# Two layers of a streaming encoder on eight cores: a new order of layer 0 and of layer 1's groups, weights stored by partition, and attention scores as pairs of 64-row matmuls

## The chip, the cores and the metric

One Trainium2 chip, all 8 cores. Each core runs the same program on its own data: two prompt streams of 2048 frames and one running stream of 16 frames. A core has TensorE (PE), VectorE (DVE), ScalarE (ACT), GpSimd (POOL) and SyncE (SP), which work from queues of their own and meet at semaphores. The metric is device time of the slowest core in microseconds.

## The reference

```python
# layer 0
z = rmsnorm(x) @ w_in0                       # -> q, k, v, g_a, u_b, v_b, g_b, 512 wide each
s_c = q_c . k_c / 8 + t5_bias, c = 0, 1      # two maps of 64 dimensions per head, 4 heads
p_c = softmax(where(key_chunk <= query_chunk, s_c, -inf))
o = rmsnorm((p_0 - lam * p_1) @ v) * 0.8
out_a = o * silu(g_a)
zv = layernorm(gelu(v_b)); out_b = gelu(u_b) * (tril(w_s) @ zv + b_s) * silu(g_b)
x = x + concat(out_a, out_b) @ w_out0
# layer 1
a, b, g = split(rmsnorm(x) @ w_in1)          # 1024 wide each
u = a * sigmoid(b)
c = depthwise_conv31(concat(state, u)) + b_dw
x = x + (silu(layernorm(c)) * silu(g)) @ w_out1
y = rmsnorm(x)
```

The new keys and values, the last 30 rows of u of each stream, and zv of the running stream are outputs too. The running stream attends to 2048 cached keys and values.

## The kernel before

All engines walk one list, `work_order()` (L95), and each emits what it has to do for a piece. So the order of that list is the order of every queue.

**Layer 0** goes through 33 tiles of 128 frames; tile 4 is the running stream (SAMPLE). Tiles 0 to 16 without 4 are stream 0, the rest stream 1. A tile of a prompt has 1 to 16 blocks of 128 keys (`blocks_of`). The loop over n lays out the attention of tile n (QK scores, PV, POST, each for 4 heads) and spreads beside it, by a table of costs (`spread`), the projections of tile n+1 and the closing work of tile n-1:

- X loads a tile of x into xg, A0 makes its norm (ACT square, POOL power, DVE scaling into xs), A0b transposes xs and DVE writes xnT (L883). xnT is one buffer, so it is written only when the last projection (G3) of the tile before is done.
- K, Q (transposed, L588), V, G0 to G3 (L570) are the projections. They, G4 and the two O alternate between the PSUM banks pA and pB. ACT copies K and V into T, DVE casts them into KT and VA, SyncE stores them.
- G2 is v_b: ACT copy and square, two POOL operations (L1139, L1141), tanh (G2b), sums (G2c: DVE L959, L961, POOL L1144 to L1152), normalisation (G2d, DVE L969), gain and offset on POOL (L1156, L1158), and on DVE under G3 the cast into ZVB (L1088). G1 is u_b, in the same way, into ZU (G1b). G0 and G3 are the gates: ACT tanh into T[:, 4], DVE into SGA and SGB.
- G4 multiplies ZVB by the mixing matrix, G4b (DVE L978) adds b_s and multiplies by ZU into T[:, 4], POOL (L1164) makes the right half of om. FIN and FINb make the left half. OT transposes om into oT, O multiplies by w_out0 in two halves (L678), DVE adds to xg, SyncE stores it to x_scr.

Scores of a chunk of up to four key blocks come in halves of two blocks: bank columns are (block, map, query). The queries lie in qT with zeros: map 0's 64 rows filled for c = 0, map 1's for c = 1, so that one matmul over 128 rows and 256 columns gives both maps of a block (L645). The bias of the last two blocks is a matmul of the identity with BT (L642), added in the bank. Banks pS0, pS1 and pM take turns. ACT writes the exponentials to PT (L804).

**Start.** GpSimd issues the seven parts of w_in0 (L1095) and w_out0, SyncE 21 small loads, among them the convolution state (scf, L1253) and the old rows of c1s (L1254), and then the next tiles of x (L1265). SETB, SETN, SETW and SETC build bias and constants; SETC also writes the zero columns ahead of each stream in u_scr. CACHE loads the cached keys and values beside tile 0, W1 the larger part of w_in1 beside tile 5.

**Layer 1** works on groups: eight of four tiles (512 columns), and last the running stream's 16 columns. A step is a group and one of 8 channel blocks: PB, PA, PG project (L692), u goes to u_scr (L1304) and comes back as U4 in four shifted copies (L1316), CV is the convolution in four column groups of the array (L703), ST sums for the layer norm. Two groups later in the list stand P2S, P2A, P2B, P2C (layer norm and gate), TL (w_out1, L732) and TF (last norm). TRU transposes the last rows of u. CV stands two steps behind its projection. N1 (POOL load of x1n, ACT, POOL, DVE) and NB (transposes) prepare the next group. PREP, at the last tile, loads w1b and builds all 32 parts of the convolution weights cw on GpSimd (L1196) ahead of the first N1. PASS2 waits for all of layer 0, then GpSimd loads w_out1.

## Time and profile before

| | us |
|---|---|
| median of 3 runs | 2013.88 (2013.82 to 2014.1) |
| profiled execution | 2015.03 |
| its span on the slowest core | 2013.5 (cores: 1995.2 to 2013.5) |

| engine | busy us | share of the span | instructions |
|---|---|---|---|
| PE (matmul) | 1595.9 | 79% | 13224 |
| PE weight loads | 905.8 | 45% | 13224 |
| DVE | 919.0 | 46% | 1891 |
| ACT | 901.4 | 45% | 1850 |
| POOL | 599.4 | 30% | 831 |

"Granted clock" is the share of 2.4 GHz that TensorE got. Matmuls overlap in the array, so a group of n ends one full duration after its last start, not after n durations. An operation's idle time before it, with what ended it, stands in brackets or behind "waited for".

### The profile page before, as it was taken

The numbers are of one execution on the slowest core, as the hardware profiler recorded it, in microseconds if no ns is written. First come the engines' busy times: TensorE is split into PE (matmuls) and PEld (weight loads), VectorE is DVE, ScalarE is ACT, GpSimd is POOL, SyncE is SP. The second block draws the span as 40 slices with busy tenths as digits, with TensorE's granted clock in tenths as the row PEclk, the third lists the DMA queues.
The fourth block names the chain that finished last, engine by engine and source line by source line (L and its number), as shares of the span: only waits on it lengthen the run. The fifth ranks groups of instructions, "written<-read, shape, count | busy, mean of one in ns | idle before, by whom it ended". The sixth has DMA issues, their size and how long they took to land.

```text
span 2013.5 us, 39320 instructions; the slowest of 8 cores (1995.2 to 2013.5 us)
## 1 busy us (share of the span) xinstructions
PE 1595.9 (79%) x13224; PEld 905.8 (45%) x13224; DVE 919.0 (46%) x1891; ACT 901.4 (45%) x1850; POOL 599.4 (30%) x831
## 2 busy tenths in 40 slices
PE   1366877788889877788898846999898998999844
PEld 1243554566666444455666633444343443344321
DVE  0244453545453545545454552253645445354352
ACT  0133433565757443555666631452543435344332
POOL 2144452544443444544434461110111111010000
PEclk7678997999999889999999968999999999999867
DMA  8935117111111111111111035444444545445321
GB/s 124 164 64 75 56 37 150 36 64 36 62 33 64 33 64 45 51 64 33 64 51 46 33 77 122 126 126 134 126 141 132 141 136 148 127 123 156 93 63 54
DMA packets 132942, 174.74 MB, mean 87 GB/s; under 512 B 29326, under 2 KB 106814, under 8 KB 132746
## 3 DMA queue, kind: packets, MB, share of 16 engines
q1 hardware_dynamic: 96794, 115.92, 19.9%
q0 software_dynamic: 35952, 56.32, 13.8%
q8 instruction: 110, 1.80, 0.4%
q14 instruction: 86, 0.70, 0.1%
HBM read 133.48 MB, written 60.79 MB: 96 GB/s over the span
## 4 chain that ended last, share of the span: by engine, by line
PE 51%; DVE 12%; issue 11%; POOL 10%; DMA 7%; ACT 5%; SPq 2%; DVEq 1%; ACTq 0%; POOLq 0%
PE pM L732 6%; PE pS L703 6%; PE pB L570 5%; PE pS L692 5%; PE pA L692 4%; PE pB L692 4%; PE pO L666 3%; PE pB L588 3%; DMA x1n<-x_scr 3%; PE pA L570 3%; PE pA L678 3%; PE pS L645 2%; POOL T L1141 2%; PE pA L588 2%; DVE T L978 2%
## 5 line engine op out<-in xcount | busy, mean ns | idle before, releaser
L570 PE MATMUL pB<-w,xnT 128*128 128x512 bf16 x1040 | 255.8, 390 | 49.3 <-ACT T L786 21.0
L804 ACT ACTIVATE PT<-pS 128x512 bf16<-128x512 f32 (+2 forms) x390 | 213.5, 572 | 67.4 <-PE pS L645 66.8
L678 PE MATMUL pA<-wo,oT 128*128 128x512 bf16 x512 | 143.4, 431 | 86.7 <-DVE T L978 85.6
L732 PE MATMUL pM<-wo,yb 128*128 128x512 bf16 (+1 forms) x528 | 141.4, 416 | 49.7 <-DVE yb L1062 30.0
L570 PEld LDWEIGHTS pB<-w,xnT 128*128 128x128 bf16 x1040 | 98.9, 100 | 154.5 <-issue 65.4
L703 PE MATMUL pS<-U,cw 128*32 128x512 bf16 (+1 forms) x2304 | 137.5, 382 | 23.9 <-ACT ysq L844 14.8
L666 PE MATMUL pO<-VA,PT 128*128 128x130 bf16 x2176 | 149.8, 224 | 1.0 <-DVE T L996 1.0
L666 PEld LDWEIGHTS pO<-VA,PT 128*128 128x128 bf16 x2176 | 139.4, 101 | 5.6 <-issue 1.6
L645 PE MATMUL pS<-qT,KT 128*128 128x256 bf16 x726 | 135.0, 281 | 7.0 <-ACT PT L804 6.8
L804 ACT ACTIVATE PT<-pM 128x512 bf16<-128x512 f32 (+1 forms) x194 | 111.6, 575 | 50.1 <-PE pM L645 49.8
L1231 POOL TENSOR_SCALAR stt<-stt 128x1 f32<-128x1 f32 (+1 forms) x33 | 6.2, 189 | 399.3 <-ACT junk L866 399.3
L678 PEld LDWEIGHTS pA<-wo,oT 128*128 128x128 bf16 x512 | 51.6, 106 | 157.2 <-issue 120.7
L772 ACT ACTIVATE T<-pB 128x512 f32<-128x512 f32 x64 | 38.2, 597 | 181.9 <-POOL om L1164 119.5
L692 PE MATMUL pS<-XN,w1a 128*128 128x512 bf16 (+1 forms) x432 | 97.3, 368 | 22.2 <-ACT SG L837 22.2
L732 PEld LDWEIGHTS pM<-wo,yb 128*128 128x128 bf16 (+1 forms) x528 | 52.3, 103 | 123.5 <-issue 74.4
L588 PE MATMUL pB<-xnT,w 128*128 128x128 bf16 x1024 | 69.6, 232 | 45.1 <-DVE xnT L883 44.6
L877 DVE TENSOR_SCALAR xs<-xg,stt 128x1024 bf16<-128x1024 f32 x33 | 24.9, 753 | 169.1 <-POOL stt L1118 169.1
L703 PEld LDWEIGHTS pS<-U,cw 128*32 128x32 bf16 x2304 | 54.5, 102 | 102.1 <-issue 64.5
L1075 DVE TENSOR_TENSOR xt<-xt,pM 128x512 f32<-128x512 f32 (+1 forms) x66 | 45.2, 685 | 116.3 <-PE pM L732 116.0
L692 PE MATMUL pA<-XN,w1a 128*128 128x512 bf16 (+1 forms) x432 | 94.7, 361 | 0.0
L692 PE MATMUL pB<-XN,w1a 128*128 128x512 bf16 (+1 forms) x432 | 92.8, 356 | 0.9 <-DVE u L1038 0.8
L1168 POOL TENSOR_SCALAR stt<-stt 128x4 f32<-128x4 f32 x33 | 6.5, 198 | 288.1 <-ACT xs L813 288.1
(188 smaller groups left out, 3205.0 us busy)
## 6 DMA issues: line engine op xcount, KB each, us to landing
U<-u_scr SPq DMA_DIRECT2D x256, 135.0 KB, 3.0
x_scr<-xg SPq DMA_DIRECT2D x33, 512.0 KB, 2.6
x1n<-x_scr POOLq DMA_DIRECT2D x33, 512.0 KB, 5.2
xg<-x SPq DMA_DIRECT2D x32, 512.0 KB, 4.3
xt<-x_scr POOLq DMA_DIRECT2D x32, 512.0 KB, 5.5
y<-xt SPq DMA_DIRECT2D x32, 512.0 KB, 3.3
ko<-T SPq DMA_DIRECT2D x32, 256.0 KB, 4.7
vo<-T SPq DMA_DIRECT2D x32, 256.0 KB, 4.7
```

Source lines behind the costliest of these rows:

```text
L570: mm = pe.matmul(bank[b][:, :], xnT[:, dt, :], w0[:, dt, j * 512 : (j + 1) * 512], start=dt == 0, stop=dt == 7)
L588: mm = pe.matmul(bank[b][:, h * 128 : (h + 1) * 128], w0[:, dt, e : e + 128], xnT[:, dt, :], start=dt == 0, stop=dt == 7)
L645: mm = pe.matmul(sc[:, j - j0, :, :], keys[:, h, s * 128 : (s + 1) * 128], qT[:, n % 2, h, :, 0:w], start=j < near_j, stop=j < near_j or j ...
L666: mm = pe.matmul(bank[b][0:w, c * 130 : (c + 1) * 130], PT[:, p, k, o : o + w], values[:, key_slot(n, j), x, :], start=q == 0 and k == 0 a ...
L678: mm = pe.matmul(bank[b][:, :], oT[:, et, :], wo0[:, et, x * 512 : (x + 1) * 512], start=et == 0, stop=et == 7)
L692: mm = pe.matmul(bank[b][:, 0:Tn], wv, XN[:, n % 2, dt, 0:Tn], start=dt == 0, stop=dt == 7)
L703: mm = pe.matmul(bank[b][32 * q : 32 * q + 32, 0:Tn], cw[:, x, q, r, :], U4[:, s % 2, q, 4 * r : 4 * r + Tn], start=r == 0, stop=r == 7, t ...
L732: mm = pe.matmul(bank["pM"][0:w, :], yb[:, n % 2, ct, i * 128 : i * 128 + w], wo1[:, ct, j * 512 : (j + 1) * 512], start=ct == 0, stop=ct ...
L804: act.activation(out=PT[:, p % NPT, k, 0:e], in_=bank[b][:, 0:e], func=AF.Exp, scale=0.125).then_inc(out[b], 1)
L978: op = dve.scalar_tensor_tensor(T[:, 4, r], bank[b][:, r], bsT[:, g : g + 1], ZU[:, r], ALU.add, ALU.mult)
L1075: dve.tensor_tensor(xv, xv, bank["pM"][0:w, :], ALU.add).then_inc(out["pM"], 1)
L1141: pool.tensor_tensor(T[:, tb_, :], T[:, tb_, :], T[:, ta, :], ALU.mult).then_inc(poly, 1)
```

## The change

It has two parts, made together. The first changes the order of the list and what is loaded when and how: in layer 0 A0 is split (the DVE scaling becomes A0c, behind G4b), G0 stands ahead of OT and G4, the cast into ZVB becomes ZV, behind A0b. G0 needs only the om of two tiles before, and G4b waits for SGA of the next tile. The halo writes and the state's loads become HALO beside tile 5, W1 moves to tile 6. Layer 1's groups are the running stream with tile 0, then 4, 4, 4, 3 tiles, then 4, 4, 4, 2, 1, 1; a group of two streams goes through u_scr and U4 as two segments. N1's load becomes N1L, on SyncE; cw is built in eight pieces CW between the N1; w_out1 is loaded behind the last O. P2S follows directly on the last ST. The host stores weights and cached values so that each partition's share of a load is one stretch. The second part makes of each score matmul two of 64 rows and 128 columns, one per map, into two banks; qT has no zeros, and Q's copy is one operation.

```diff
+def make_groups():
+    groups, t = [[SAMPLE, position(0)]], 1
+    for size in (4, 4, 4, 3, 4, 4, 4, 2, 1, 1):
+        groups.append([position(k) for k in range(t, t + size)])
+        t += size
+    return groups
...
+def segments(g):
+
+    if g == 0:
+        return [(2, 0, 0, NSAMPLE), (0, 0, NSAMPLE, 128)]
+    t = prompt_tile(GROUPS[g][0])
+    return [(t // NTILE, t % NTILE * 128, 0, tokens_of(g))]
...
+        if n + 1 < NT:
+            beside.append(("G0", n + 1, 0))
         if n > 0:
             beside.append(("OT", n - 1, 0))
         beside.extend([("G4", n, 0), ("G4b", n, 0)])
+        if n + 2 < NT:
+            beside.append(("A0c", n + 2, 0))
         if n + 1 < NT:
-            beside.extend([("G2c", n + 1, 0), ("G1b", n + 1, 0), ("G0", n + 1, 0)])
+            beside.extend([("G2c", n + 1, 0), ("G1b", n + 1, 0)])
...
         if n + 2 < NT:
             beside.append(("A0b", n + 2, 0))
+        if n + 1 < NT:
+            beside.append(("ZV", n + 1, 0))
...
         if n == SAMPLE + 1:
+            beside.append(("HALO", 0, 0))
+        if n == SAMPLE + 2:
             beside.append(("W1", 0, 0))
         if n == NT - 1:
-            beside.append(("PREP", 0, 0))
-            beside.extend([("N1", 0, 0), ("N1", 0, 1), ("NB", 0, 0), ("N1", 0, 2), ("NB", 0, 1), ("N1", 0, 3), ("NB", 0, 2), ("NB", 0, 3)])
+            beside.extend([("PREP", 0, 0), ("N1L", 0, 0), ("N1L", 0, 1), ("CW", 0, 0), ("N1", 0, 0), ("N1L", 1, 0), ("CW", 0, 1), ("N1", 0, 1), ("N1L", 1, 1), ("NB", 0, 0), ("CW", 0, 2)])
...
+    closing = {0: [("ONES", 0, 0)], 1: [("FINb", last, 0)], 3: [("OT", last, 0)], 4: [("O", last, 0), ("O", last, 1), ("WO1", 0, 0)], 6: [("PASS2", 0, 0)]}
...
-    w0 = sb0("w0", [128, 8, 3584], BF16)
+    w0 = sb0("w0", [128, 7, 8, 512], BF16)
...
-    qT = sb0("qT", [128, 2, 4, 2, 128], BF16)
+    qT = sb0("qT", [128, 2, 4, 128], BF16)
...
+                blocks = [*range(near_j, j1), *range(j0, near_j)]
+                for j in blocks:
+                    s = key_slot(n, j)
+
+                    for c in range(2):
+                        r = slice(c * 64, (c + 1) * 64)
+                        o = bank[b[c]][:, (j - j0) * w : (j - j0 + 1) * w]
+                        mm = pe.matmul(o, keys[r, h, s * 128 : (s + 1) * 128], qT[r, n % 2, h, 0:w], start=j < near_j, stop=j < near_j or j == last)
+                        if j == blocks[-1]:
+                            mm.then_inc(full[b[c]], 1)
...
-                for c in range(2):
-                    r = slice(c * 64, (c + 1) * 64)
-                    op = act.activation(out=qT[r, n % 2, :, c, :], in_=bank[b][r, :].rearrange("p (h t) -> p h t", h=4), func=AF.Copy)
-                op.then_inc(out[b], 1)
+                act.activation(out=qT[:, n % 2, :, :], in_=bank[b][:, :].rearrange("p (h t) -> p h t", h=4), func=AF.Copy).then_inc(out[b], 1)
...
+                for c in range(2):
+                    b = uses[(*piece, c)][0]
+                    at.wait_ge(*complete(*piece, c))
+                    act.activation(out=PT[:, p % NPT, c, 0 : (j1 - j0) * w], in_=bank[b][:, 0 : (j1 - j0) * w], func=AF.Exp, scale=0.125).then_inc(out[b], 1)
...
         for j in [1, 2, 0, 5, 4, 3, 6]:
-            pool.dma_start(out=w0[:, :, j * 512 : (j + 1) * 512], in_=w0v[:, :, j * 512 : (j + 1) * 512]).then_inc(w0_in[j], 16)
+            pool.dma_start(out=w0[:, j, :, :], in_=win0_d.ap()[:, j, :, :]).then_inc(w0_in[j], 16)
...
-        sp.dma_start(out=scf[:, :, :], in_=sct_d.ap().rearrange("(c p) t -> p c t", p=128)).then_inc(state_in, 16)
-        sp.dma_start(out=c1s_d.ap()[0:14, :], in_=sc_d.ap()[16:30, :]).then_inc(c1s_kept, 16)
...
+            elif kind == "HALO":
+                at.wait_ge(pv_done, 8 * (SAMPLE + 1))
+                sp.dma_start(out=scf[:, :, :], in_=sct_d.ap().rearrange("(c p) t -> p c t", p=128)).then_inc(state_in, 16)
+                sp.dma_start(out=c1s_d.ap()[0:14, :], in_=sc_d.ap()[16:30, :]).then_inc(c1s_kept, 16)
...
+            elif kind == "N1L":
+                k = number_of(n, x)
+                tile = tiles_of(n)[x]
+                projections_done(at)
+                at.wait_ge(x1_kept[tile % 4], x_loads(tile))
+                at.wait_ge(x1_scaled, k - 1 if k > 1 else 0)
+                sp.dma_start(out=x1n[:, k % 2, :], in_=x1_d.ap()[tile]).then_inc(x1_in[k % 2], 16)
```

## Rows read from the trace of the kernel before

**Rows 1.** Windows: stretch, length, busy us of each engine (instructions), granted clock, DMA share, GB/s

```profile
105.70:1121.30 1015.60, 836.72 (x7543) 553.45 (x7544) 501.50 (x1262) 533.19 (x1196) 435.89 (x536) 0.94 0.21 56
1121.30:1219.50 98.20, 60.16 (x564) 45.13 (x565) 48.30 (x73) 45.53 (x104) 44.97 (x68) 0.77 0.26 61
1219.50:1298.50 79.00, 63.93 (x453) 28.59 (x451) 17.62 (x25) 21.62 (x38) 11.88 (x19) 0.91 0.59 137
1298.50:1895.92 597.42, 548.65 (x3873) 237.83 (x3872) 286.60 (x383) 257.42 (x417) 76.52 (x152) 0.97 0.48 133
1895.92:2013.50 117.58, 58.57 (x663) 25.43 (x661) 47.33 (x94) 33.12 (x78) 8.73 (x21) 0.69 0.20 62
...
831.50:862.40 30.90, 25.15 (x217) 16.05 (x218) 16.29 (x42) 15.20 (x34) 13.88 (x17) 0.94 0.16 53
1085.72:1121.32 35.60, 30.74 (x312) 22.08 (x313) 16.05 (x42) 23.40 (x51) 13.53 (x17) 1.00 0.14 46
...
1895.92:1943.30 47.38, 27.74 (x463) 14.59 (x462) 24.58 (x43) 17.98 (x43) 3.36 (x8) 0.68 0.27 78
```

**Rows 2.** Waits of a light tile: who waited for whom, us, times, longest

```profile
PE pA L678 <- DVE T L978: 3.3, 1, 3.3
...
DVE ZVB L1088 <- POOL T L1158: 1.9, 1, 1.9
```

**Rows 3.** Timeline of that tile: start us, length us, engine, line, operation

```profile
830.09 1.22 DVE L883 TENSOR_TENSOR xnT<-pT,cols 128x1024 bf16<-128x1024 bf16 x1
...
854.58 1.04 POOL L1152 TENSOR_TENSOR stt<-stt,nhalf 128x4 f32<-128x4 f32 x1
...
856.56 1.10 DVE L969 TENSOR_SCALAR T<-T,stt 128x128 f32<-128x128 f32 x4
...
857.95 0.69 DVE L949 SCALAR_TENSOR_TENSOR SGB<-T,pB 128x512 bf16<-128x512 f32 x1 [0.29 <-ACT T L772]
...
860.93 1.22 DVE L883 TENSOR_TENSOR xnT<-pT,cols 128x1024 bf16<-128x1024 bf16 x1
```

**Rows 4.** Timeline and groups: short matmuls on TensorE (last row: count, busy, mean ns)

```profile
1045.39 0.61 PE L576 MATMUL pT<-idb,xs 128*128 128x128 bf16 x8
...
1045.83 0.60 PE L645 MATMUL pS<-qT,KT 128*128 128x256 bf16 x4
...
233.35 0.58 PE L645 MATMUL pS<-qT,KS 128*128 128x32 bf16 x17
...
L645 PE MATMUL pS<-qT,KS 128*128 128x32 bf16 x51 | 1.9, 176 | 0.0
```

**Rows 5.** Timeline of TensorE around a convolution step in column groups

```profile
1431.64 0.61 PE L576 MATMUL pT<-idb,xs 128*128 128x128 bf16 x8
1432.18 1.91 PE L703 MATMUL pS<-U,cw 128*32 128x512 bf16 x32
1434.02 0.39 PE L710 MATMUL pO<-yb,onesb 128*128 128x512 bf16 x1
```

**Rows 6.** Chain of waits in the start, and TensorE's timeline (third row)

```profile
16.66 18.21 SPq L1254
34.92 21.01 DMA xg<-x
...
83.07 3.34 PE L570 MATMUL pA<-w,xnT 128*128 128x512 bf16 x8 [3.42 <-DMA w<-w_in]
...
142.28 13.67 DMA vo<-T
```

**Rows 7.** Chain of waits between the layers: start us, us, what

```profile
1168.34 18.31 POOL cw L1196 x32
```

**Rows 8.** Timeline of SyncE's queue in the sample's steps of layer 1

```profile
1930.69 1.74 SPq L1316 DMA_DIRECT2D U<-u_scr  x4
1932.53 0.38 SPq L1304 DMA_DIRECT2D u_scr<-u  x1
1934.12 3.21 SPq L1316 DMA_DIRECT2D U<-u_scr  x4
```

More of the change, by code:

```diff
@@ L23 @@
 NSAMPLE = 16
-NG = 8
 NEG = -80000.0
@@ L164, in work_order @@
     }
-    steps = [(g, c) for g in range(NG + 1) for c in range(8)]
+    steps = [(g, c) for g in range(NG) for c in range(8)]
     for s in range(len(steps) + 18):
@@ L189, in work_order @@
         half = (len(norms) + 1) // 2
-        if 0 < s < len(steps):
+        if s < len(steps):
             out.extend([("PB", g, c), ("PA", g, c)])
+        out.extend(closing.get(s, []))
         out.extend(norms[:half])
@@ L207, in work_order @@
             out.append(("ST", *steps[s - 3]))
+            if steps[s - 3][1] == 7:
+                out.append(("P2S", steps[s - 3][0], 0))
         while tails:
@@ L264, in count_uses @@
         elif kind == "QK":
-            for c in range(len(halves(n, x[1]))):
+            for c in range(2):
                 use((*piece, c), S_BANKS[turn["S"] % 3])
@@ L283, in count_uses @@
     return table
-def halves(n, q):
-    j0, j1 = chunks(n)[q]
-    cut = max(j0, j1 - 256 // width_of(n))
-    return [(cut, j1)] + ([(j0, cut)] if cut > j0 else [])
 def chunks(n):
@@ L569, in project @@
             for dt in range(8):
-                mm = pe.matmul(bank[b][:, :], xnT[:, dt, :], w0[:, dt, j * 512 : (j + 1) * 512], start=dt == 0, stop=dt == 7)
+                mm = pe.matmul(bank[b][:, :], xnT[:, dt, :], w0[:, j, dt, :], start=dt == 0, stop=dt == 7)
             mm.then_inc(full[b], 1)
@@ L586, in project_transposed @@
                 for dt in range(8):
-                    e = j * 512 + h * 128
-                    mm = pe.matmul(bank[b][:, h * 128 : (h + 1) * 128], w0[:, dt, e : e + 128], xnT[:, dt, :], start=dt == 0, stop=dt == 7)
+                    mm = pe.matmul(bank[b][:, h * 128 : (h + 1) * 128], w0[:, j, dt, h * 128 : (h + 1) * 128], xnT[:, dt, :], start=dt == 0, stop=dt == 7)
             mm.then_inc(full[b], 1)
@@ L659, in tensor_program @@
                 for c in range(2):
-                    for q in range(len(chunks(n))):
+                    at.wait_ge(*copied("QK", n, (x, len(chunks(n)) - 1), c))
+                    for q, (j0, j1) in enumerate(chunks(n)):
                         p = place[n, x, q] % NPT
-                        for k, (j0, j1) in enumerate(halves(n, q)):
-                            at.wait_ge(*copied("QK", n, (x, q), k))
-                            for j in range(j0, j1):
-                                o = (2 * (j - j0) + c) * w
-                                mm = pe.matmul(bank[b][0:w, c * 130 : (c + 1) * 130], PT[:, p, k, o : o + w], values[:, key_slot(n, j), x, :], start=q == 0 and k == 0 and j == j0, stop=j0 == 0 and j == j1 - 1)
+                        for j in range(j0, j1):
+                            mm = pe.matmul(bank[b][0:w, c * 130 : (c + 1) * 130], PT[:, p, c, (j - j0) * w : (j - j0 + 1) * w], values[:, key_slot(n, j), x, :], start=q == 0 and j == j0, stop=j0 == 0 and j == j1 - 1)
                     mm.then_inc(pv_done, 1)
@@ L795, in scalar_program @@
                 w = width_of(n)
+                j0, j1 = chunks(n)[q]
                 p = place[n, h, q]
@@ L1320, in sync_program @@
+                for q, t0, _, w in segments(n):
+                    for j in range(4):
+                        sp.dma_start(
+                            out=U4[32 * j : 32 * j + 32, s % 2, :, first : first + w + 28],
+                            in_=bass.AP(u_d, (q * D + x * 128) * PITCH + t0 + 1 + j, [[PITCH, 32], [32 * PITCH, 4], [1, w + 28]]),
+                        ).then_inc(u4_in[s % 2], 16)
+                    first += w + 28
             elif kind == "TF":
-                k = 4 * n + x
+                k = number_of(n, x)
```

249 lines of the change are left out of this document (126 added, 123 removed), and 1 row of the table late.

## The prediction, made before the changed kernel ran

> **What bounds the kernel now.** I read the busy time by stage first [rows 1]. Layer 0's steady part, from the K projection of tile 1 to that of tile 32, takes 1015.6 of 2013.5 us: 31 periods of 32.8 us on average, with TensorE busy 82%. The way from there to layer 1's first projection takes 98.2 us at 61% and a granted clock of 0.77. Layer 1 is a first group of 79.0 us, seven groups of 597.4 / 7 = 85.3 us with TensorE at 92%, and an end of 117.6 us at 50%. The 105.7 us that are left are the start.
>
> The chain of waits and the waits of one light tile come second [rows 2, 3]. Its period is 30.84 us (from xnT at 830.09 to xnT at 860.93), but TensorE is busy for only 25.15 us [rows 1]; it stands 3.3 us before the first half of O, since VectorE's G4b still holds bank pA. The last wait of the period is ZVB's: VectorE waits 1.9 us for POOL's two operations on T and only then makes xnT, on which the next tile starts. So a light tile is bound by a ring of short operations through ACT, POOL and DVE, not by TensorE. A heavy tile (14 key blocks) has a period of 35.60 us with 30.74 us of TensorE [rows 1]; there TensorE nearly binds.
>
> **The change part by part.**
>
> *Order of layer 0.* It removes no operation; three pieces move. ZV, the copy into ZVB, now comes behind xnT of the tile after, so xnT no longer waits for POOL. Behind G2d it needs SGB (ready at 857.95 + 0.69) instead of ZVB, behind which it starts at 860.93: 2.3 us [rows 3]. G0 moves ahead of OT and G4. Bank use alternates, so the first O now takes the bank that SGA frees, not G4b's: its 3.3 us of waiting go. A0c (the scaling of xs, which waits for POOL) goes behind G4b, which takes 0.6 us off G4b's start; against it SGA now stands ahead of oT. The operations from G4b to G2d follow earlier by part of this, and G2d no longer finds SGA and an addition in front of it (gv_rstd is ready at 854.58 + 1.04, G2d starts at 856.56: 0.9 us [rows 3]). Together 2.3 + 0.9 = 3.2: the period falls to 27.6 us. What is late next: ZV now holds VectorE behind xnT for about 1 us, and the second O's addition, which frees bank pA for the next V, lands only some 0.2 us ahead of that V. The bounds are 1.3 us a tile (that bank becomes the wait) and 4.5 us. 20 of the 31 periods have at most 10 blocks: 20 x 3.2 = 64 us.
>
> *Pairs.* A block of scores is now one matmul of 256 columns: at 2.4 GHz (granted clock 1.00 in the heavy tile [rows 1]) 256 columns are 0.107 us, 0.109 as they follow each other (four end after 0.60, with the way through the array [rows 4]). It becomes two of 64 rows and 128 columns, on different halves of the array and in two banks. If they run beside each other a block takes what one of 128 columns takes, 0.056 us (eight transposes end after 0.61 = 0.22 + 7 x 0.055 [rows 4]). Issue doesn't forbid it: the sample's scores, 17 matmuls of 32 columns each with its own weight load, end after 0.58 us, so (0.58 - 0.18) / 16 = 0.025 us each, and a pair needs 0.05 [rows 4]. That groups on parts of the array do run together, this trace shows for column groups: the 32 convolution matmuls of 512 columns take 1.84 us where eight at full width take 1.73 (start of the next, 1434.02, less 1432.18) [rows 5]. The same rows show the price of going in: eight transposes from 1431.64 should end their issue at 1432.09, and the convolution starts at 1432.18: 0.09; going out costs 1.84 - 1.73 = 0.11. Each stretch of scores pays both, 0.2 us. A heavy tile of 14 blocks has 56 blocks of scores in 15 stretches that other matmuls separate: -56 x 0.053 + 15 x 0.2 = 0.0 us. Bounds: -3.0 (switches free) and +3.0 (0.4 each). I take zero, since the only rows of such a switch say 0.2.
>
> The Trainium skill ("TensorEngine Tiling (Array Packing)", Key Properties) says that tiles of the array work independently, and that a change of tiling mode drains the array. The second half speaks against this change; the convolution's two edges agree with it, the scores' edges no run shows yet.
>
> The exponentials stay two of up to 512 columns for each chunk, but a chunk with one or two blocks left needs two where one did; half the tiles have such a chunk, 4 x 0.2 us of ScalarE each (my estimate of what is fixed in one), beside TensorE. Q's copy becomes one operation instead of two. Neither stands on the ring.
>
> *Heavy tiles, both parts.* TensorE's 30.74 us stay; of the 4.9 us of idle time the order removes the wait for G4b and the one for SGA: 35.6 to about 31.5. Over the 11 periods with 11 to 16 blocks I take 3.1 us on average, since those with 11 to 13 are about 31 us now and can't go under their TensorE work of 28 to 30: 34 us. Between 15 and 60.
>
> The halo of the convolution's scratch and the sample's state move from the start to tile 5. SyncE issues them in order, VectorE waits for one landing (some 5 us), and K's and V's stores queue behind: +5 us once. Steady part: -64 - 34 + 5 = -93 us.
>
> *Start.* SyncE stands 18.2 us at the issue of the sample's old rows, behind the state's short rows; x of tile 1 is issued only at 34.92 and lands 21.0 us later, and all of tile 0 behind it waits [rows 6]. Both loads leave the start. x is then issued at 16.7, and its successors move up by at most 18.2 us. But up to 83.07 TensorE waits for columns of w_in too [rows 6], and the weights keep their bytes. I take 10 us, bounds 0 and 18. The order of ZV is counted above.
>
> *To layer 1.* POOL builds all convolution weights in one go (18.31 us), and only then, at 1186.65, do four tiles of x take their turns of load, ACT, POOL and DVE, 33 us up to layer 1 or 7 to 8 each [rows 1, 7]. Now loads are SyncE's and prefetched, and the 8 builds (2.3 us each) go between. Six tiles instead of four at about 4 us: 24 + 9 for the start of it and the last head, 33 instead of the 18.3 + 32.8 + 4 for the issues before = 55 us. -22 us, bounds -8 and -38.
>
> *Layer 1.* Group 0 is the sample and one tile. Its steps are SyncE's: two stores (0.38 each; the loads behind one follow 1.6 us after its issue) and eight loads at 1.74 / 4 = 0.43 [rows 8], so 5.8 us a step and 47 for eight, instead of 79.0 (where the end of layer 0 also lies). Twenty-seven tiles in groups of 4 or 3: 27 x 21.3 = 576, less 29 because the first two of these groups have little late work beside them: 547. The groups of 2, 1 and 1: a step can't go under the round trip through the scratch, 1.6 us and up to 3.2 for four loads in the sample's steps [rows 8], with the rest 5, so 40 us each, and five products of the group before stand in the first steps of each (+10, +12, +2): 144. The end behind the last step is 117.6 - 47.4 = 70 us now [rows 1], and a group of four tiles drains in it beside the sample; with one tile ahead of one tile I take 38, bounds 30 and 55. Sum 47 + 547 + 144 + 38 = 776 against 794.0: -18, bounds +25 and -45.
>
> **The sum.** -93 - 10 - 22 - 18 = -143 us on a span of 2013.5. The profiled execution took 2015.0 with what lies around its span, 1.2 above the median of 2013.9, so I count from the median: 1871 us.
>
> **The rivals.**
>
> A, the forecast: 1871.
>
> B, another link holds the ring. ZV on VectorE, or the bank that the second O gives back late, leaves 1.3 of the 3.2 us: +38 for the light tiles and +15 for the heavy ones, 1924. For it: VectorE's queue is in order and full around xnT. Against: ZVB's reader, G4, comes half a period later.
>
> C, the switches into 64-row form cost nothing or the drains fall into gaps: 11 heavy tiles x 3 us, 1838. For it: between two chunks TensorE sometimes waits for ScalarE anyway.
>
> D, longer runs of the weights starve the short transfers. While the cache keys load in rows of 4 KB of result, V's store takes 13.67 us to land [rows 6]. The weights now have 8 to 12 KB runs. If each short packet waits for one long one, x of tile 1 lands no earlier than now, and tile 7 stands up to 13 us longer beside w1a, with 10 more at tile 32: 1871 + 35 = 1906. The Trainium skill ("DMA: Bandwidth & Descriptors", Queues, rings and completion order) has the engines take turns between queues by whole packets; that would be this case, and the 13.67 us agree.
>
> E, slower than before: the two halves don't overlap, and each waits until the one before has left the array. Then a block takes 2 x 0.22 = 0.45 us, the transpose's full duration twice, in place of 0.109. A tile of 14 blocks gets 56 x 0.34 = +19 us; over all tiles, less what the light ones hide, +275: 2146. It decides from about 0.3 us a pair, where layer 0 has eaten the 143 us. Against it: the 0.025 us of the sample's scores [rows 4].
>
> **Chances.** A 0.50, B 0.17, C 0.16, D 0.12, E 0.05. Eight in ten lie from 1825 to 1940; this takes in B, C and D with the bounds of layer 1. A measurement of this kernel tells about 0.2% (4 us) from no change. Faster 0.94, same 0.01, slower 0.05.
>
> **What would show it.** The xnT operations of light tiles 27 to 28 us apart, with no wait for POOL's T ahead of them; 29 or more means B. In heavy tiles, two 64-row matmuls with nearly one start, and about 0.1 us lost at each edge of a stretch; four pairs in 0.22 us plus edges. x of tile 1 issued before 20 us; its landing tells D. Layer 1's first projection about 76 us behind the last K. The steps of group 0 and of the last two groups near 5 to 6 us. The forecast falls if pairs take over 0.15 us, or if the small groups' steps take over 7.

## The result, and the profile after

The changed kernel takes 1959.03 us (median of 4 runs), beside 2013.99 us for the kernel before on the same chip: 0.9717 of it, 95% interval 0.9693 to 0.9742. It is faster by 2.8%, where 7% was forecast (1871 us, eight in ten from 1825 to 1940). The profiled execution took 1959.95 us; its span is 1958.4. Some executions fall into a slower state of the chip, with a lower granted clock; they count in the medians but not in the ratios and intervals, and for e7 and e8 below, where most did so, the two undisturbed times are given.

Windows of the changed kernel: stretch, length, busy us of each engine (instructions), granted clock, DMA share, GB/s. In order: the steady part of layer 0, the way to layer 1, its first group, seven groups, the groups of 2, 1 and 1 tiles with the end; then a light and a heavy tile.

```profile
116.65:1079.00 962.35, 819.61 (x8682) 510.41 (x8683) 506.34 (x1262) 516.02 (x1226) 445.62 (x538) 0.95 0.22 59
1079.00:1169.60 90.60, 62.24 (x730) 42.95 (x728) 37.04 (x78) 48.55 (x109) 44.59 (x68) 0.81 0.28 78
1169.60:1228.10 58.50, 30.51 (x622) 24.54 (x619) 8.09 (x26) 10.04 (x31) 3.69 (x6) 0.76 0.44 83
1228.10:1760.30 532.20, 506.75 (x3881) 229.65 (x3880) 259.82 (x364) 245.57 (x409) 52.09 (x116) 0.98 0.51 138
1760.30:1958.40 198.10, 129.45 (x1655) 82.85 (x1653) 87.42 (x176) 77.21 (x178) 16.60 (x37) 0.85 0.34 96
832.50:860.00 27.50, 25.56 (x273) 15.66 (x271) 16.08 (x42) 15.45 (x37) 14.14 (x18) 1.00 0.19 60
1007.50:1042.80 35.30, 31.43 (x353) 19.69 (x346) 18.41 (x46) 22.29 (x53) 15.95 (x19) 0.95 0.14 46
```

Held against the windows of before [rows 1]:

| part | before | after | difference | forecast |
|---|---|---|---|---|
| start, to K of tile 1 | 105.7 | 116.7 | +11 | -10 |
| steady part of layer 0 | 1015.6 | 962.4 | -53 | -93 |
| way to layer 1 | 98.2 | 90.6 | -8 | -22 |
| layer 1 | 794.0 | 788.8 | -5 | -18 |

The start's 105.7 and 116.7 are where the K projection of tile 1 begins. The four parts add to the 55 us gained. Inside the steady part, the spaces between the xnT operations say more. The eight light tiles of the second stream (1 to 8 blocks) went from 31.1 us on average to 27.4. The eight tiles of 9 to 12 blocks went from 31.3 to 29.9, the six of 13 to 16 blocks that lie before the way to layer 1 from 35.9 to 35.5. The two tiles beside HALO and W1 went together from 75.4 to 87.4.

A light tile no longer has the wait of 3.3 us for G4b [rows 2]. Waits in the one from 832.5, us, times, longest:

```profile
PE pA L733 <- DVE oT L1065: 1.6, 1, 1.6
...
DVE ZVB L1146 <- POOL T L1211: 1.2, 1, 1.2
```

ZVB still waits for POOL, but behind xnT, where nobody waits for it. TensorE is busy for 25.56 of 27.50 us, where it was 25.15 of 30.90 [rows 1].

### The profile page after: what moved, and what is told of

Its sections match the earlier page's. It is cut to its first block, busy times and chain, and to the rows that moved or that the text cites. A ratio compares the mean times of both kernels' runs of the same rounds, so it can differ in the third digit from the quotient of the medians.

```text
span 1958.4 us, 45145 instructions; the slowest of 8 cores (1935.1 to 1958.4 us)
## 1 busy us (share of the span) xinstructions
PE 1572.7 (80%) x15696; PEld 905.5 (46%) x15696; DVE 917.0 (47%) x1959; ACT 907.4 (46%) x1971; POOL 578.8 (30%) x797
## 4 chain that ended last, share of the span: by engine, by line
PE 49%; issue 11%; DVE 11%; DMA 8%; ACT 8%; POOL 6%; SPq 5%; DVEq 1%; ACTq 0%; POOLq 0%
PE pM L789 6%; PE pS L759 5%; PE pA L747 5%; PE pB L747 5%; PE pS L747 4%; PE pO L721 4%; PE pA L733 4%; PE pB L623 3%; PE pA L623 3%; ACT PT L857 2%; DMA vo<-T 2%; PE pB L640 2%; DMA x_scr<-xg 2%; SPq L1381 2%; PE pS L701 2%
## 5 line engine op out<-in xcount | busy, mean ns | idle before, releaser
L857 ACT ACTIVATE PT<-pS 128x512 bf16<-128x512 f32 (+3 forms) x432 | 217.4, 532 | 139.1 <-PE pS L701 137.5
L623 PE MATMUL pB<-w,xnT 128*128 128x512 bf16 x784 | 188.8, 384 | 2.9 <-ACT T L839 2.9
L759 PE MATMUL pS<-U,cw 128*32 128x512 bf16 (+4 forms) x3072 | 136.2, 323 | 40.7 <-DMA U<-u_scr 37.9
L857 ACT ACTIVATE PT<-pM 128x512 bf16<-128x512 f32 (+4 forms) x216 | 116.0, 537 | 81.4 <-PE pM L701 80.7
L701 PE MATMUL pS<-qT,KT 64*128 64x128 bf16 x1443 | 117.7, 221 | 35.3 <-ACT PT L857 34.7
L623 PE MATMUL pA<-w,xnT 128*128 128x512 bf16 x536 | 129.3, 385 | 4.6 <-DVE xg L1070 1.8
L789 PEld LDWEIGHTS pM<-wo,yb 128*128 128x128 bf16 (+1 forms) x528 | 50.5, 100 | 120.9 <-issue 71.6
L747 PE MATMUL pA<-XN,w1a 128*128 128x512 bf16 (+4 forms) x528 | 99.1, 334 | 7.9 <-ACT tb L883 7.9
L747 PE MATMUL pB<-XN,w1a 128*128 128x512 bf16 (+4 forms) x528 | 97.3, 330 | 2.8 <-DVE u L1096 2.8
L747 PE MATMUL pS<-XN,w1a 128*128 128x512 bf16 (+4 forms) x528 | 95.3, 324 | 0.8 <-ACT SG L889 0.8
L1194 POOL TENSOR_TENSOR T<-T 128x512 f32<-128x512 f32 x66 | 89.2, 1351 | 10.4 <-ACT xs L802 0.5
```

The lines of the kernel that those rows point to most:

```text
L623: mm = pe.matmul(bank[b][:, :], xnT[:, dt, :], w0[:, j, dt, :], start=dt == 0, stop=dt == 7)
L701: mm = pe.matmul(o, keys[r, h, s * 128 : (s + 1) * 128], qT[r, n % 2, h, 0:w], start=j < near_j, stop=j < near_j or j == last)
L747: mm = pe.matmul(bank[b][:, 0:Tn], wv, XN[:, n % 2, dt, 0:Tn], start=dt == 0, stop=dt == 7)
L759: mm = pe.matmul(bank[b][32 * q : 32 * q + 32, c0 : c0 + w], cw[:, x, q, r, :], U4[:, s % 2, q, first + 4 * r : first + 4 * r + w], start= ...
L789: mm = pe.matmul(bank["pM"][0:w, :], yb[:, n % 2, ct, offset_of(n, i) : offset_of(n, i) + w], wo1[:, j, ct, :], start=ct == 0, stop=ct == 7)
L857: act.activation(out=PT[:, p % NPT, c, 0 : (j1 - j0) * w], in_=bank[b][:, 0 : (j1 - j0) * w], func=AF.Exp, scale=0.125).then_inc(out[b], 1)
```

## The experiments

Each kernel was timed beside runs of the kernel before, so the ratios are what is compared. A change of 0.002 in them is about 4 us.

| kernel | what it is | median us | ratio to before (95%) |
|---|---|---|---|
| changed | | 1959.0 | 0.9717 (0.9693 to 0.9742) |
| e1 | changed, old scores | 1955.2 | 0.9706 (0.9674 to 0.9738) |
| e2 | changed, old order of layer 0 | 2030.1 | 1.0074 (1.0053 to 1.0095) |
| e3 | changed, w_in0 and w_out0 by rows | 1938.6 | 0.9624 (0.9599 to 0.9649) |
| e4 | changed, all weights by rows | 1927.7 | 0.9565 (0.9543 to 0.9587) |
| e5 | e4, CW late | 1928.8 | 0.9569 (0.9548 to 0.9590) |
| e6 | e4, OT ahead of G0 | 1915.6 | 0.9502 (0.9467 to 0.9537) |
| e7 | e4, x of tile 1 early | 1919.7 and 1926.7 | 0.9546 (0.9508 to 0.9583) |
| e8 | e4, first group of 400 columns | 1929.5 and 1930.9 | 0.9580 (0.9557 to 0.9604) |
| e9 | e5, norms early | 1922.8 | 0.9519 (0.9493 to 0.9545) |
| e10 | e6, old scores | 1914.1 | 0.9484 (0.9470 to 0.9498) |
| e11 | e4, full last group | 1913.7 | 0.9486 (0.9470 to 0.9502) |
| e12 | what gave time, together | 1869.6 | 0.9268 (0.9245 to 0.9291) |

### e1 and e2: which part carries the gain

e1 is the changed kernel with the scores of before:

```diff
-                        mm = pe.matmul(o, keys[r, h, s * 128 : (s + 1) * 128], qT[r, n % 2, h, 0:w], start=j < near_j, stop=j < near_j or j == last)
+                        mm = pe.matmul(sc[:, j - j0, :, :], keys[:, h, s * 128 : (s + 1) * 128], qT[:, n % 2, h, :, 0:w], start=j < near_j, stop=j < near_j or j == last)
```

> The changed kernel with the scores of the kernel before (queries among zeros, one matmul of 256 columns a block, two half banks a chunk), everything else as changed. Theory: in the changed trace a stretch of four blocks of pairs takes 0.33 us and about 0.1 us goes at each of its edges, so the pairs give back what they save, and they give nothing in any tile; the gain of the light tiles (30.8 to 27.4 us) is the order's. Then this kernel keeps light tiles of 26.8 to 27.6 us and heavy ones of 35 to 37, and takes 1945 to 1965 us (the changed one 1959). Rival: the pairs free time on ScalarE (one copy of Q, not two) or on TensorE that the light tiles need; then they come back by 1 us or more each and the time is 1985 or above. Second rival: the pairs' exps, of which both halves are released only when the whole chunk is scored, hold up the heavy tiles; then these fall by 1 us or more and the time is 1935 to 1945.

e2 has the pairs and the old order:

```diff
-            beside.append(("A0", n + 2, 0))
-        if n + 1 < NT:
-            beside.append(("G0", n + 1, 0))
+            beside.extend([("A0", n + 2, 0), ("A0c", n + 2, 0)])
...
+            beside.extend([("G2c", n + 1, 0), ("G1b", n + 1, 0), ("G0", n + 1, 0)])
...
+            beside.extend([("G2d", n + 1, 0), ("G3", n + 1, 0), ("ZV", n + 1, 0)])
```

> The changed kernel with the order of layer 0 of the kernel before: A0c behind A0 at once, G0 behind G1b, ZV behind G3, and with them the old waits of ScalarE's G0 and VectorE's G4b. Pairs, groups, weights by partition kept. Theory: the order carries the gain of the light tiles and nothing of the heavy ones: 20 light tiles come back to 30.5 to 31 us (+64), tiles of 9 to 12 blocks to 31.3 (+10), and the heavy ones (35.0 to 37.4) lose the wait of the copy of oT behind the gate SGA, and may fall by up to 1 us: 2020 to 2035 us. Rival: SGA ahead of oT is what stops the heavy tiles from going below 35; then they fall to about 32.5 here, 11 by 2.5, and the time is 2000 to 2008. Second rival: pairs carry the light tiles' gain: then they stay near 27.5 and the time is under 1975.

Measured: e1 1955.2 us, e2 2030.1 us. In e2 all eight light tiles are back at 31.0 us on average; in e1 they stay at 27.4. So the light tiles' gain is the order's; over all tiles the order is worth 71 us between e2 and the changed kernel, and without it the rest of the change, its long runs of weights included, is slower than before. The pairs give nothing in the time: the two totals can't be told apart by their intervals. But e1 isn't equal tile by tile. Its tiles of 13 to 16 blocks take 33.9 us on average, against 35.5 with pairs; its layer 1, on another core, is 3 us longer. So both times came as expected, but of e1's theory the part on heavy tiles (35 to 37 us, nothing from the pairs) fell, and of e2's too: they rose to 36.4 and didn't fall by up to 1 us. The rival of a shorter heavy tile in e2 (32.5) fell as well.

TensorE around a stretch of four pairs in the changed kernel (timeline: start us, length us, engine, line, operation):

```profile
1061.30 0.90 PE L721 MATMUL pO<-VA,PT 128*128 128x130 bf16 x13
1062.13 0.40 PE L701 MATMUL pS<-qT,KT 64*128 64x128 bf16 x8
1062.46 1.90 PE L623 MATMUL pA<-w,xnT 128*128 128x512 bf16 x8
```

Four blocks take 1062.46 - 1062.13 = 0.33 us. The two matmuls of a pair start 3 to 4 ns apart and the next pair 56 ns later, so they do run together: 4 x 0.056 = 0.224, and 0.106 is left for the exit. On the way in, 13 PV matmuls end their issue at about 1061.30 + 0.90 - 0.22 + 0.056 = 1062.04, which leaves 0.09. Against 4 x 0.109 = 0.436 [rows 4] the stretch with both edges, 0.42, saves 0.02 us. The Trainium skill ("TensorEngine Tiling (Array Packing)", Key Properties) says that changing the tiling mode drains the engine; the time left at both edges here agrees with it.

### e3 and e4: the start, and who is starved

```diff
-    win0_d = din("w_in0", [128, 7, 8, 512])
+    win0_d = din("w_in0", [D, 3584])
...
-            pool.dma_start(out=w0[:, j, :, :], in_=win0_d.ap()[:, j, :, :]).then_inc(w0_in[j], 16)
+            pool.dma_start(out=w0[:, j, :, :], in_=win0_d.ap().rearrange("(dt p) e -> p dt e", p=128)[:, :, j * 512 : (j + 1) * 512]).then_inc(w0_in[j], 16)
```

> The changed kernel with w_in0 and w_out0 alone loaded by rows, as before (in DRAM [1024, 3584] and [1024, 1024]; the layout in SBUF is kept). Theory (long transfers hold up short ones): in the changed trace packets of 8192 bytes alternate with SyncE's short ones, the table of the bias is a matmul at 85.2 us (before 61.0), and the first K stands at 116.7 (before 105.7). By rows the start falls back by 10 to 12 us, and the rest of the kernel is the same: 1946 to 1950 us. Rival: the later start is the new SyncE queue's or the x loads' and not the packets'; then the start stays at 115 and the time at 1957 to 1961.

> The one with w_in0 and w_out0 by rows, and w_in1 and w_out1 by rows as well. Theory: layer 1's weights have packets of 12288 bytes and more, and hold up vo, x and x_scr in the tile where they are loaded (50.9 us against 44.4 before) and the stores of u in the first group of layer 1 (58.5 us for it): both fall, by 5 and 5 to 10 us, so that the time is 10 to 15 below the kernel with w_in0 alone by rows, 1933 to 1940. Rival: what arrives there is bound by bytes and not by the length of packets; then it is within 4 us of the one with w_in0 alone by rows, or up to 5 above, since short packets take longer a byte.

Measured: 1938.6 and 1927.7 us, both below what was expected. The xnT of tile 1 stands at 96.0 us in e3 and 96.8 in e4, against 115.2 with long runs and 104.2 before. The layout alone takes away the start's gain of 8 us and 11 us more.

DMA queues from 0 to 100 us of the changed kernel (packets, MB, share of the time of 16 engines), and the landing of w_in's parts (count, KB, median us):

```profile
q0 software_dynamic: 1296, 9.44, 56.8%
q1 hardware_dynamic: 5086, 4.56, 16.3%
...
w<-w_in POOLq DMA_DIRECT2D x7, 1024.0 KB, 32.0
```

The same of e4:

```profile
q0 software_dynamic: 9360, 9.44, 67.0%
q1 hardware_dynamic: 5328, 4.67, 20.1%
...
w<-w_in POOLq DMA_DIRECT2D x7, 1024.0 KB, 54.3
```

The same 9.44 MB go in packets of 7.3 KB that hold an engine for 0.568 x 1600 / 1296 = 0.70 us each, or of 1 KB at 0.115 us. The weights land earlier with long ones, 32.0 against 54.3 us after issue. SyncE's transfers pay. Its chain of waits in the changed kernel (start us, us, what):

```profile
7.62 12.22 SPq L1306
19.88 6.25 SPq L1307
...
55.52 24.62 DMA xg<-x
...
91.39 4.42 DMA gd_scr<-gds
...
99.12 2.38 DMA near<-gd_scr
```

Each of seven small loads (L1306 to L1310) holds the queue for 4.7 to 12.2 us, where in e4 the same seven take 0.5 to 2.0 us; and x of tile 1, first for issue at 16.7 by my reckoning, is issued at 55.52. Chain of e4:

```profile
15.82 30.30 DMA xg<-x
...
57.37 11.09 DMA gd_scr<-gds
...
72.27 11.86 DMA near<-gd_scr
```

x goes out at 15.82, as forecast, and lands at 46. The bias table then pays 23 us for its way out and back, beside the weights that still come. The Trainium skill ("DMA: Bandwidth & Descriptors", Queues, rings and completion order) says that an engine takes queues in turn by whole packets; 0.70 us against 0.115 for each packet of this profile fits it, but that the two queues' packets alternate one for one isn't shown.

Layer 1's weights matter where they load in layer 0. In the tile beside W1 (50.9 us, before 44.4) the chain of the changed kernel is

```profile
330.61 16.55 DMA x_scr<-xg
348.17 15.63 DMA vo<-T
```

and in e4 (43.3 us)

```profile
310.71 8.61 DMA x_scr<-xg
320.50 15.17 DMA vo<-T
```

The store of x1 is 8 us shorter, which is the tile's gain; vo's takes as long as with long runs. The first group of layer 1 took 57.7 us in e4, 59.4 in e3 and 58.5 in the changed kernel: that part of the expectation (5 to 10 us) fell, the long runs of w_out1 aren't what makes it slow.

### e6 and e10: two waits in the heavy tiles

```diff
         if n > 0:
-            beside.append(("OT", n - 1, 0))
+            beside.insert(len(beside) - (n + 1 < NT and len(chunks(n)) > 2), ("OT", n - 1, 0))
```

The number subtracted is 1 in tiles of 9 blocks and more, so there OT goes in one place ahead of G0.

> The kernel with all weights by rows, with OT of the tile before put ahead of G0 of the tile after in the tiles of 9 to 16 blocks (32 tiles less 16). Theory (the copy of oT stands behind the gate SGA on VectorE, and SGA behind ScalarE's square of x and its exps): in the heavy tiles TensorE waits 1.9 us a tile for oT and in those of 9 to 12 blocks 1.5; the waits go and come back in part as the wait of G4 for its bank (2.4 to 2.8 us a tile in the old order), so that 16 tiles fall by 0.5 to 1.5 us: 1904 to 1920. Rival: ScalarE's exps set the heavy tiles, which the pairs release later (the kernel with the old scores had them at 33.2 to 35.1); then the oT wait turns into a longer wait for the banks pS and pM, and the time stays at 1924 to 1931.

> The kernel with all weights by rows and OT ahead of G0 from 9 blocks on (1915.6 us), with the scores of the kernel before. Theory: two waits hold the heavy tiles at 35.0 to 37.5 us with TensorE busy for 31, and they add: the copy of oT behind the gate SGA (its removal gave 0.2 to 2.3 us a tile) and ScalarE's exps, of which two fall due together only when a whole chunk of pairs is scored (old scores alone gave 0.7 to 2.9 us a tile). Both gone, the heavy tiles come to 31.5 to 33, light ones stay at 27.3, and the time is 1902 to 1910 us. Rival: both edits shorten the same wait (what frees the order frees the banks), so the second brings nothing: 1912 to 1920.

TensorE's waits over two tiles of 13 and 14 blocks (us, times, longest), changed kernel, 70.3 us for both tiles:

```profile
PE pA L733 <- DVE oT L1065: 3.8, 2, 1.9
PE pS L701 <- ACT PT L857: 1.5, 3, 0.6
PE pS L693 <- ACT PT L857: 1.3, 2, 0.7
PE pM L701 <- ACT PT L857: 0.6, 2, 0.4
PE pM L693 <- ACT PT L857: 0.5, 1, 0.5
```

Over the same two tiles of the kernel before, bank pA was held by G4b:

```profile
PE pA L678 <- DVE T L978: 5.5, 2, 2.8
```

Where the wait for oT comes from is seen in VectorE's timeline of such a tile (in brackets the idle time before):

```profile
1065.41 0.69 DVE L999 SCALAR_TENSOR_TENSOR SGA<-T,pA 128x512 bf16<-128x512 f32 x1 [4.98 <-ACT T L825]
...
1067.09 0.68 DVE L1065 COPY oT<-pT 128x1024 bf16<-128x1024 bf16 x1
```

and in ScalarE's:

```profile
1063.60 1.06 ACT L802 ACTIVATE xs<-xg 128x1024 bf16<-128x1024 f32 x1
...
1064.63 0.60 ACT L825 ACTIVATE T<-pA 128x512 f32<-128x512 f32 x1
```

G0's tanh (L825) stands on ScalarE behind the exponentials and the square of x; VectorE idles 4.98 us for it with the copy of oT behind. Measured: e6 1915.6 us, 0.0063 or 13 us less than e4. Tiles of 13 to 16 blocks take 34.2 us (e4 35.5), those of 9 to 12 blocks 29.5 (29.9). The wait for oT is gone from e6's trace, the waits for the score banks are as they were (3.7 us for two tiles), and another has taken a part of its place:

```profile
PE pA L733 <- DVE SGA L999: 2.7, 2, 1.4
```

The granted clock has a share in this gain. Windows of the changed kernel around its wait of 1.9 us for oT in the tile of 13 blocks:

```profile
1030.00:1031.50 1.50, 0.00 (x0) 0.00 (x0) 1.39 (x5) 0.68 (x3) 0.00 (x0) 1.00 0.00 0
1033.00:1034.50 1.50, 1.50 (x6) 0.55 (x4) 0.67 (x2) 0.00 (x0) 1.50 (x2) 0.50 0.00 0
```

TensorE stood still, and behind it the clock was at 1.2 GHz for some 3 us. This tile's clock is 0.95 on average and it takes 35.3 us; where it stays at 1.00 on other cores, it takes 33.9. Of the 48 heavy tiles of all eight cores (13 to 16 blocks), 26 have 0.95 in e4 and none in e6, where the longest stand is 1.4 us. At 1.00 throughout, e4's six would average 34.7 us. So of the 1.3 us a tile that e6 gains on the profiled cores, about 0.5 are the shorter wait and 0.8 the clock. What decides whether the clock falls after such a wait isn't shown: e1 has waits of up to 2.3 us, and 13 of its 48 tiles have 0.95.

e10 takes the pairs away as well; two tiles then take 65.4 us, and TensorE waits:

```profile
PE pA L739 <- DVE SGA L1010: 2.7, 2, 1.4
PE pS L706 <- ACT PT L868: 1.7, 2, 1.0
```

The waits for the score banks fell from 3.7 to 1.7 us for the two tiles; TensorE's busy time fell by 0.5 us (61.25 to 60.78). My reading, which the order of the program supports and no run isolates, is that with pairs both banks of a chunk are filled at the same moment, and the next chunk, which needs two of three, waits until ScalarE has emptied one; with halves the first bank's exponential runs while the second half is scored. The heavy tiles are at 33.1 us on average, 1.1 below e6 at the same clock of 1.00. The two effects add in the tiles (35.5, 34.2, 33.1), as the theory had it, though not down to its 31.5 to 33. In the time, 0.9484 against 0.9502 is inside the intervals, and the 1914.1 us miss the 1902 to 1910 expected.

### e5, e8, e9 and e7: the way between the layers, and the start again

e5 moves six of eight CW into layer 1's first steps:

```diff
             out.extend([("PB", g, c), ("PA", g, c)])
+        if s < 6:
+            out.append(("CW", 0, s + 2))
```

> The kernel with all weights by rows, and of the eight pieces CW (the convolution's weights, four GpSimd products each, 2.5 us a piece) six moved out of the last tile of layer 0 into the first six steps of layer 1, the other two behind the last N1. Theory: from 1110 us on the chain to the first projection of layer 1 goes through GpSimd, which is busy 9.5 of 10 us with a CW between any two N1, and so spaces the norms by 3.7 us; without them they stand about 1.5 us closer for six tiles, and the way from the last xnT to the first projection (94.5 us) falls by 8 to 12: 1916 to 1920 us. Rival: the loads of x1n and their landing (8.1 us for the first) space the norms as much; then it falls by under 3 us, 1925 to 1930, and the later pieces may cost the first convolutions 2 us.

> The kernel with all weights by rows, with a first group of layer 1 of 400 columns (the sample and three tiles) and then groups of 4, 4, 4, 1 | 4, 4, 4, 2, 1, 1 tiles, in place of 144 columns and then 4, 4, 4, 3 | 4, 4, 4, 2, 1, 1; so four tiles are normed ahead of layer 1 and not six. Theory: a step of the group of 144 columns is not bound by work but by the two transfers of u (7 to 8 us a step, 57.7 us for the group, where its columns at the rate of a full group would take 20), so columns put into it are nearly free: the group takes about 76 us, the small group at the end of the sequence 50 in place of 78, and the way to layer 1 falls by 4 to 10 us since two norms fewer stand before it: 1905 to 1920. Rival: the group of one tile in the middle costs as much as the first one did (58) and the norms of the second group disturb the first; then it is 1925 to 1935.

e5 changed nothing that can be measured, and from the last xnT to layer 1 it has 91.4 us (e4 94.5). In e8 two norms fewer stand there, and it is 91.1. So neither GpSimd's products nor the number of norms set it, and both theories fell. What does, at least in part, is SyncE's queue. Timeline of the changed kernel:

```profile
1114.12 22.22 SPq L1353 DMA_DIRECT2D x_scr<-xg  x2
1136.43 1.39 SPq L1364 DMA_DIRECT2D x1n<-x_scr  x2
```

The first x1n goes out at 1136.43, although its condition, the last projection (G3 of tile 32), has been met since 1110: it stands behind the store of x1 of tile 31, which waits for that tile's last O from 1114 to 1136. e9 puts the loads at the head of the last tile's list and spreads the norms between G4 and the two O:

```diff
+        if n == NT - 1:
+            beside.extend([("PREP", 0, 0), ("N1L", 0, 0), ("N1L", 0, 1)])
         if n > 0:
             beside.extend([("POST", n - 1, 3), ("FIN", n - 1, 0)])
...
+        if n == NT - 1:
+            beside.extend([("N1", 0, 0), ("N1L", 1, 0)])
```

> The kernel with all weights by rows and the pieces CW late (1928.8 us: in it the norms did not come earlier), and beside these the first loads of x1n put at the head of the last tile's list and the norms between G4, O and O, not behind the last O. Theory: SyncE serves its queue in order; the first load of x1n stands behind the store of x1 of tile 31, which waits 22.6 us for VectorE's last sum of O, and is issued at 1103; layer 1 then starts 34 us after it. Ahead of that store it can go when the last projection is done (1068), so the first projection of layer 1 stands where the last attention ends, and the way from the last xnT (91 to 94 us) falls to 75 to 83: 1912 to 1920 us. Rival: TensorE's own queue (the attention of tile 32 with its exps) ends at about 1125 in any case, and the transposes of the norms stand behind it: then it falls by under 4 us, 1924 to 1929.

Measured: 1922.8 us, 0.9519 against e5's 0.9569, 10 us less. In its trace the first loads go ahead of the last store (at 1113.27):

```profile
1085.27 0.33 SPq L1360 DMA_DIRECT2D x_scr<-xg  x1
1085.69 22.16 SPq L1371 DMA_DIRECT2D x1n<-x_scr  x4
```

and the way from the last xnT is 83.7 us, just above the 75 to 83 expected; the time misses its 1912 to 1920. The loads left the queue some 22 us earlier, and the way is 8 us shorter, so something else takes over; and e9 moved the norms together with the loads, so their shares aren't told apart.

e8's first group took 72.5 us for 400 columns against 57.7 for 144, so columns there are cheap, as expected; but its single tile in the middle took 71.6 us, where 50 were expected, and nothing is left of it (0.9580 against 0.9565).

e7 moves one line of SyncE's program, the load of x of tile 1, up behind that of tile 0.

> The kernel with all weights by rows, and the load of x of tile 1 issued by SyncE right behind that of tile 0, not behind 15 small setup loads. Theory: x of tile 1 lands at 46 us (30.3 us after its issue), VectorE stands in its queue before it and with it the bias table (the matmul SETB waits 16 us for its left side), the store and load of the table (11 and 12 us) and the first bias in use; early it lands by 25, SETB stands 10 to 15 us earlier, and the xnT of tile 1 at 84 to 88 us, not 96.8: 1915 to 1920 us. Rival: the weights (seven of 1 MB and two for the output, landing until about 80 us) set the first tile; then SETB moves and xnT does not: 1925 to 1930.

The xnT of tile 1 stands at 90.2 us against 96.8 in e4; the ratio is 0.0019 lower, inside the intervals, and the 84 to 88 us expected are missed. SETB now stands at 41.5 us and not 51.2, but the chain runs on through the table: its store takes 13.58 us there and the load 11.71, against 11.09 and 11.86. So a part of the 10 us is lost in the store.

### e11: what small last groups are worth

```diff
-    for size in (4, 4, 4, 3, 4, 4, 4, 2, 1, 1):
+    for size in (4, 4, 4, 3, 4, 4, 4, 4):
```

> The kernel with all weights by rows (1927.7 us) with a last group of four tiles in layer 1 in place of groups of 2, 1 and 1 (all else of the groups as changed: 144 columns first). Theory: small last groups pay less than their work since a step of 128 columns still takes 3.5 to 10 us of transfers and norms: from the start of the group of 256 columns to the end are 182 us in the profile of the kernel by rows; one full group takes 77 us and its tail (two steps, the statistics, eight TL) 75 to 85. So the end comes earlier or stays: 1905 to 1925. Rival: the tail of a full group (norms of 512 columns and four tiles' output with nothing beside them) takes 110 us or more; then the small groups are worth what they were made for: 1932 to 1945.

Measured: 1913.7 us, 0.9486 against e4's 0.9565, 16 us less. Windows of the changed kernel for the groups of 2, 1 and 1 (the last with the end):

```profile
1760.30:1825.30 65.00, 53.70 (x537) 33.24 (x536) 34.24 (x48) 28.10 (x55) 6.29 (x14) 0.92 0.41 118
1825.30:1876.90 51.60, 35.88 (x537) 24.24 (x536) 25.23 (x48) 22.14 (x55) 6.40 (x14) 0.97 0.42 122
1876.90:1958.40 81.50, 39.87 (x583) 25.37 (x581) 27.95 (x80) 26.97 (x68) 3.91 (x9) 0.72 0.22 61
```

and of e11 for its last group of four tiles, and its end:

```profile
1738.30:1813.00 74.70, 71.84 (x514) 31.25 (x521) 36.01 (x54) 32.88 (x52) 4.66 (x11) 1.00 0.47 131
1813.00:1908.10 95.10, 41.55 (x186) 13.96 (x187) 40.32 (x50) 22.03 (x33) 9.20 (x22) 0.72 0.23 79
```

The kernel to hold it against is e4, which has the three small groups and otherwise the same program:

```profile
1734.00:1928.30 194.30, 124.53 (x1644) 81.87 (x1653) 87.39 (x176) 77.31 (x178) 16.59 (x37) 0.87 0.33 97
```

There three groups take 194.3 us, not the 182 that I had reckoned with, and one takes 169.8, although its tail is 95 us and not the 75 to 85 expected. A group of 128 columns has as many matmuls as one of 256 (537), and each group is a run of eight steps. The end behind the last full group is long, 95 us, but only one group is paid ahead of it.

### e12: together

> All edits that gave time in one kernel, on the changed one: all weights by rows; OT ahead of G0 from 9 blocks on; the scores of the kernel before; x of tile 1 loaded behind x of tile 0; x1n loads and norms early, the pieces CW late; a full last group. Theory: they lie in different stages and add: by the ratios measured, from 0.9565 of before by rows, 0.0063 less for the order of OT, 0.0018 for the scores, 0.0019 for x, 0.0046 for the norms and 0.0079 for the last group, that is 0.934 of before, 1880 to 1890 us beside a kernel before of 2014 to 2018. Rival: the gains of the last tile's norms and of the last group share something (the granted clock falls as TensorE works more densely, or the early norms hold up the exps in the last tile), and it stays at 1895 to 1905.

Measured: 1869.6 us, 0.9268 (0.9245 to 0.9291). It is below the 1880 to 1890 expected and beats both kernels, the one before by 7.3%. The gains together are 0.007 more than their sum. That it lands on the 1871 forecast for the changed kernel is chance: its weights, scores and groups aren't those of the changed kernel. In its profile all parts are shorter than in e4: start 7 us, steady part 17, way to layer 1 15 (79.2 us), layer 1 20. That the early norms gain more beside the old scores (79.2 against 83.7) is a reading of two traces; it wasn't tested by itself. The rival, gains that eat each other, fell.

## Why the prediction was wrong, step by step

The sign was right, the size wrong by 88 us, and the time lies above the range. The forecast's likeliest case, A, isn't what happened; D is what happened in one part, and the gains of the heavy tiles, of the way to layer 1 and of layer 1 were put too high as well.

- **Start, -10 forecast, +11 measured.** The step failed. That x goes out at 16.7 once the state's loads are gone was right for weights by rows (15.82 in e4, start 7 us shorter than before), but the change also makes the weights' runs long, and I kept that as a rival at 0.12. It is shown: e3 takes the xnT of tile 1 from 115 to 96 us by the layout alone. D's price, 35 us on the whole, is near the 31 us between e4 and the changed kernel; its places weren't quite right, so that this is in part luck. I had x of tile 1 landing no earlier than before, at 56, and it landed at 80; tile 7 paid 8 us for 13, and tile 32 stood no longer.
- **Light tiles, 3.2 us each forecast for 20.** Right up to 8 blocks: 27.4 us measured for 27.6, the wait for G4b gone, ZVB's wait behind xnT. e2 shows that it is the order's. Fourteen such tiles gave 48 us for 45. Too large for the four of 9 and 10 blocks: 4 us for 13. There too TensorE then waited 1.8 us for oT.
- **Heavy tiles, -34 for 11 periods, -13 measured.** The step failed, and it is the largest miss of the steady part: 21 of its 40 us. (The 11 are ten periods of 11 to 16 blocks, which gave 9 us, and the running stream's tile, which gave 4.) I took away the wait for bank pA and let nothing come in its place, although my own text says that SGA now stands ahead of oT. TensorE's busy time rose little (31.4 for 30.74), and the waits were oT behind SGA (e6) and, longer than before, the score banks (3.9 us for two tiles against 1.7; e10). Behind the first the clock fell as well in about half the tiles, for 1.4 us each. With both edits the tiles are at 33.1 and not 31.5; G0's gate still keeps bank pA 1.4 us a tile.
- **Pairs, zero net.** Right for TensorE: 0.056 us a pair, 0.09 and 0.11 at the edges. Missed: the banks, 1.1 us a heavy tile. I weighed the exponentials by how many they are, not by when they fall due. C, switches for nothing, is excluded by the timeline, and so is E.
- **HALO, +5.** With W1 moved, the two tiles cost 12 us more together, where 5 less their gain as light tiles, -1, was forecast: 13 to 14 of the steady part's 40 us. In e4 it is 3 (78.7 against 75.4), so most of it was again the long runs.
- **To layer 1, -22 forecast, -8 measured.** The step failed in its first link. Loads that are SyncE's are not prefetched when they stand behind a store that waits 22 us. I had counted what was removed from GpSimd's queue, and not what the load was moved behind. e9, with the loads ahead of that store, takes 8 us off; the rest stays open.
- **Layer 1, -18 forecast, -5 measured.** Seven groups took 532 us for 547. The first took 58.5 for 47: TensorE waits 26.0 us there for U, and SyncE's eight loads of a step take 3.7 to 5.3 us to issue, not 3.4 [timeline below]. The last groups with the end took 198 for 182, and the 16 us lie in the group of two tiles: 65.0 us for 50, since I put only the round trip of u there, and TensorE alone is busy for 53.7. The other two took 51.6 and 81.5 for 52 and 80. e11 gives the sign of that item: as made, the small groups cost 16 us against one full group.
- **B.** At 1924 it lies nearer the time than A, but its link wasn't there: the ring of the light tiles broke as forecast.

SyncE's timeline in the first group of the changed kernel:

```profile
1180.20 4.83 SPq L1381 DMA_DIRECT2D U<-u_scr  x8
1185.12 0.85 SPq L1369 DMA_DIRECT2D u_scr<-u  x2
1188.14 5.25 SPq L1381 DMA_DIRECT2D U<-u_scr  x8
1193.49 0.85 SPq L1369 DMA_DIRECT2D u_scr<-u  x2
```

A step is 8.4 us here (1185.12 to 1193.49), of which 2.2 us go from the end of the stores' issue to the first load, where I had 1.6 from their start.

Added up: start 21, steady part 40, way to layer 1 14, layer 1 13; together 88.

## What to carry to other kernels

Where a change moves an operation within a queue or to another, look at what then stands behind what, and how long that one waits; two of my lost terms (oT behind SGA, x1n behind the store of x1) are this. A layout that makes one transfer faster can make its neighbours wait longer, as here: time the short transfers beside it and not only the long one. Compare tiles at the same granted clock before a wait gets the whole difference. And a smaller last group shortens the tail only by what it doesn't pay again in steps.

## What was not expected of the hardware

- Runs of 8 KB in place of 1 KB bring the same 9.44 MB of weights 1.7 times earlier (32.0 against 54.3 us to land), while the start as a whole is 18 us longer.
- SyncE doesn't only wait longer for its data, it stands at the issue: 12.22 us for a load of 256 KB that takes 0.60 us to issue in e4.
- Two 64-row matmuls on two halves of the array start 3 to 4 ns apart, and a stretch of four such pairs saves 0.02 us over matmuls of twice the columns.
- Behind a wait of 1.9 us TensorE's clock fell to 1.2 GHz for some 3 us in about half the heavy tiles (26 of 48 in e4), and in none of e6's, with 1.4 us.
